# Split weight tiles held four deep, and two of them handed to the next stage

### What is the reference?

```python
def swiglu(h, w1, w3, w2):
    return (jax.nn.silu(h @ w1) * (h @ w3)) @ w2

def first_block(x, ...):
    for i in range(DEPTH):                       # DEPTH = 2
        h = swiglu(rmsnorm(x, norm_pre[i, 0]), ffn_w1[i, 0], ffn_w3[i, 0], ffn_w2[i, 0])
        x = x + 0.5 * rmsnorm(h, norm_post[i, 0])
        h = rmsnorm(x, norm_pre[i, 1])
        h = s5_mixer(h, ...) if i == 0 else conv_mixer(h, ...)
        x = x + rmsnorm(h, norm_post[i, 1])
        h = swiglu(rmsnorm(x, norm_pre[i, 2]), ffn_w1[i, 1], ffn_w3[i, 1], ffn_w2[i, 1])
        x = x + 0.5 * rmsnorm(h, norm_post[i, 2])
    return x

def second_block(x, c, ...):
    for layer in range(DEPTH):
        sh1, sc1, g1, sh2, sc2, g2 = jnp.split(silu(c) @ ada_w[layer] + ada_b[layer], 6, axis=-1)
        h = x * (1.0 + sc1) + sh1
        y = retention(h, ...) if layer == 0 else nsa(h, ..., *shared)
        x = layer_norm(ALPHA * x + g1 * y, ...)
        h = x * (1.0 + sc2) + sh2
        y = peer(h, ...)      # product keys, top 16 of 16384 experts for each of 8 heads
        x = layer_norm(ALPHA * x + g2 * y, ...)
        if layer == 0:
            shared = nsa_shared_kv(...)
    return x
```

### What does the change do?

`parts` grows from four halves to eight, so four split tiles are held. A stage begins with its first two tiles split (`AHEAD = 2`), splits tile f + 2 where it split tile f, and at its end splits the first two tiles of the next stage; the entries split nothing any more. `entering_products` waits for both of its tiles at once, and takes the low parts of both in the same pass as the high parts, where the second tile's low part had a pass of its own at the end. To make room, `k.other` now shares the memory of `k.pickT`, and a scratch area for DMA descriptors is set to 1024 bytes.

```diff
-HALVES = 4
+HALVES = 8
+AHEAD = 2
...
     def split_hi(self, act, n, i=0, halves=(0, 1)):
         act.wait_ge(self.landed[n % RING], 16 * (n // RING + 1) + 16 * i)
         for half in halves:
-            if not known(i) or n >= 2:
+            if not known(i) or n >= HALVES // 2:
 
                 act.wait_ge(self.used, 2 * n + half - HALVES + 1 + 2 * RING * i)
...
         def _(act):
             norm.squares(act, 0)
-            k.w.split_hi(act, last + 1)
             norm.squares(act, 1)
...
         def _(act):
-            for n in range(done, 2):
-                k.w.split_hi(act, first + n)
             for kc in range(KC):
                 act.wait_ge(s["e_turned"], self.banks(kc))
...
             for cols in IN_HALVES:
                 v.tensor_scalar(k.tmp[:, 1, cols], k.x[:, 1, cols], inv, None, ALU.mult).then_inc(s["e_normed"], 1)
-            k.w.split_lo(v, first)
             for kc in range(KC):
...
         for f in range(n):
             if after and f >= 2:
                 after(act, f - 2)
-            if f >= done_hi:
-                k.w.split_hi(act, first + f)
-        if ahead and not leave:
-            k.w.split_hi(act, first + n)
+            if f + AHEAD < n + ahead:
+                k.w.split_hi(act, first + f + AHEAD)
         if after:
             for f in range(max(n - 2, 0), n):
                 after(act, f)
...
         if opens(kc):
             k.w.wait_split(pe, n, half)
+            k.w.wait_split(pe, n + 1, half)
         pe.wait_ge(s["e_hi"], kc + 1)
-        pe.matmul(high(0), of(0, kc, 0), k.hT[:, 0, kc, :], start=kc == 0, stop=False)
-        pe.matmul(high(0), of(0, kc, 1), k.hT[:, 0, kc, :], start=False, stop=False)
-        if opens(kc):
-            pe.wait_ge(k.w.hi_done, 2 * (n + 1) + half + 1)
-        pe.matmul(high(1), of(1, kc, 0), k.hT[:, 0, kc, :], start=kc == 0, stop=False)
-    for kc in range(KC):
-        pe.wait_ge(s["e_lo"], kc + 1)
-        last = pe.matmul(low(0), of(0, kc, 0), k.hT[:, 1, kc, :], start=False, stop=kc == KC - 1)
-        if closes(kc):
-            last.then_inc(k.w.used, 1)
-        pe.matmul(low(1), of(1, kc, 0), k.hT[:, 1, kc, :], start=False, stop=False)
-    for kc in range(KC):
-        if opens(kc):
-            k.w.wait_split(pe, n + 1, kc // (KC // 2))
-        last = pe.matmul(high(1), of(1, kc, 1), k.hT[:, 0, kc, :], start=False, stop=kc == KC - 1)
-        if closes(kc):
-            last.then_inc(k.w.used, 1)
+        for t in range(2):
+            pe.matmul(high(t), of(t, kc, 0), k.hT[:, 0, kc, :], start=kc == 0, stop=False)
+            pe.matmul(high(t), of(t, kc, 1), k.hT[:, 0, kc, :], start=False, stop=False)
+    for t in range(2):
+        for kc in range(KC):
+            pe.wait_ge(s["e_lo"], kc + 1)
+            last = pe.matmul(low(t), of(t, kc, 0), k.hT[:, 1, kc, :], start=False, stop=kc == KC - 1)
+            if closes(kc):
+                last.then_inc(k.w.used, 1)
...
         def ending(eng, split, post, close, gate):
 
 
-            n = first + n_tiles - 2
+            def next_stage(n, half):
+                if ahead:
+                    split(eng, first + n_tiles + n, 0, (half,))
             post(items - 1, (items - 1) % BODY)
-            split(eng, n, 0, (0,))
+            next_stage(0, 0)
             if close:
                 close(items - 1, (items - 1) % BODY)
-            split(eng, n, 0, (1,))
-            split(eng, n + 1, 0, (0,))
+            next_stage(0, 1)
+            next_stage(1, 0)
             gate()
-            split(eng, n + 1, 0, (1,))
+            next_stage(1, 1)
...
         @block.gpsimd
         def _(pool):
-            beside.lo_parts(pool, 0, HELD)
-            k.w.split_lo(pool, extra)
+            beside.lo_parts(pool, AHEAD, HELD + AHEAD)
...
+        k.other = k.pickT[:, 0:2, :]
...
-        k.other = sb("other", [P, 2, T])
...
-    nc = bacc.Bacc("TRN2", target_bir_lowering=False, num_devices=1)
+    nc = bacc.Bacc("TRN2", target_bir_lowering=False, num_devices=1, dynamic_dma_scratch_size=1024)
```

More of the change, by code:

```diff
@@ L1099, in _ @@
             act_first(act)
+        for m in range(done, AHEAD):
+            k.w.split_hi(act, first + m)
         for f in range(n):
@@ L1115, in tile @@
         def tile(f, j, i):
-            if not known(f) or f >= done:
-                k.w.split_lo(v, first + j, i)
+            k.w.split_lo(v, first + AHEAD + j, i)
+        for m in range(done, AHEAD):
+            k.w.split_lo(v, first + m)
         if beside:
             for f in range(n):
-                if f >= done:
-                    k.w.split_lo(v, first + f)
+                if f + AHEAD < n + ahead:
+                    k.w.split_lo(v, first + f + AHEAD)
                 beside(v, f)
         else:
-            rounds(v, n, RING, tile)
-        if ahead and not leave:
-            k.w.split_lo(v, first + n)
+            rounds(v, n + ahead - AHEAD, RING, tile)
         if beside:
@@ L1535, in held_downs @@
     first = k.w.take(items)
+    k.w.split_to = first + items + AHEAD
     @block.sync
@@ L1560, in item @@
         def item(f, j, i):
-            k.w.split_lo(v, first + j, i)
+            k.w.split_lo(v, first + j + AHEAD, i)
             if known(f):
@@ L1681, in some @@
                 for _ in range(n):
-                    if at >= done:
-                        split(eng, first + at, 0)
+                    split(eng, first + at + AHEAD, 0)
                     work(eng, at, s)
                     at += 1
-            some(2 * ups)
+            for n in range(done, AHEAD):
+                split(eng, first + n, 0)
+            some(2 * ups - AHEAD)
             post(0, 0)
@@ L1697, in splits_beside @@
                 some(per - 1)
[L1698 to L1706, removed]
+            ending(eng, split, post, close, gate)
+            for n in range(2):
+                work(eng, at + n, s)
         def splits(eng, split, post, done, close, gate):
@@ L1714, in splits @@
                 close(0, 0)
+            for n in range(2 * ups, 2 * ups + AHEAD):
+                split(eng, first + n, 0)
             def one(g, j, i):
@@ L1726, in one @@
                 for u in range(1, per):
-                    split(eng, steady + j * per + u, turns(i))
+                    split(eng, steady + AHEAD + j * per + u, turns(i))
             rounds(eng, items - 2, BODY, one)
[L1729 to L1736, removed]
+            ending(eng, split, post, close, gate)
         @block.scalar
@@ L1769, in _ @@
                 splits(act, k.w.split_hi, item, done_hi, close if paired else None, gate)
[L1770 to L1773, removed]
+            load_root_table(k, act)
         @block.vector
@@ L1819, in gated_mlp, with ffn @@
             leave.leave(s, block, first + n_tiles - 1)
-def ffn(k, i, j, entry, leave, early=(), beside=None, ahead=1, paired=True):
+def ffn(k, i, j, entry, leave, early=(), beside=None, ahead=AHEAD, paired=True):
     factor = (lambda f, j: k.other[:, j % 2, :]) if paired else (lambda f, j: k.ps[:, 4 + j % 4, T:2 * T])
@@ L2123, in after @@
             act.activation(at.u[:, f, :], k.ps[:, 4 + f % 4, 0:T], ACT.Copy).then_inc(s["stored"], 1)
-        splitting(k, block, first, KC, after, entry=entry)
+        splitting(k, block, first, KC, after, entry=entry, ahead=AHEAD)
         to = chunks.rearrange("p (c j) q -> p c j q", j=4)
@@ L2258, in low @@
                 v.tensor_tensor(k.hT[:, 1, g, :], at.y[:, g, :], k.hT[:, 0, g, :].bitcast(F32), ALU.subtract)
[L2260 to L2263, removed]
+            for g in range(groups):
                 low(g)
@@ L2320, in s5 @@
     s5_gate(k, uT, yT)
-    project_rows(k, ahead=1, late=row_loads(k, "post01"), entry=GivenEntry(k, yT), leave=leave)
+    project_rows(k, ahead=AHEAD, late=row_loads(k, "post01"), entry=GivenEntry(k, yT), leave=leave)
 def s5_gate(k, uT, yT):
@@ L2348, in sigmoid @@
                 act.activation(uT[:, f, :], k.ps[:, 4 + f % 4, 0:T], ACT.Sigmoid, bias=col(k, "s5_b_glu", f)).then_inc(s["stored"], 1)
-            for f in range(done, KC):
+            for f in range(KC):
                 if f >= 2:
                     sigmoid(f - 2)
-                k.w.split_hi(act, first + f)
-            k.w.split_hi(act, first + KC)
+                k.w.split_hi(act, first + f + AHEAD)
             sigmoid(KC - 2)
@@ L2365, in gate @@
                 v.tensor_tensor(yT[:, f, :], yT[:, f, :], uT[:, f, :], ALU.mult).then_inc(s["gated"], 1)
-            for f in range(done, KC):
-                k.w.split_lo(v, first + f)
+            for f in range(KC):
+                k.w.split_lo(v, first + f + AHEAD)
                 if f >= 3:
                     gate(f - 3)
-            k.w.split_lo(v, first + KC)
             gate(KC - 3)
@@ L2418, in conv @@
     with stage(k, names + Entry.sems + " " + MOD_SEMS + LEAVE_SEMS) as (s, block):
-        entry.enter(s, block, first, done)
+        entry.enter(s, block, first, k.w.split_before(first))
```

(49 more changed lines are left out.)

65 lines of the change are left out of this document (20 added, 45 removed).

### What did one profiled run look like?

The page is one execution under the profiler, slowest core; times in us unless marked ns, Lnnn a source line. Parts: engine busy times, 40 slices in busy tenths (PEclk is TensorE's granted clock), DMA queues, the critical chain, the costliest instruction groups (busy, mean ns, idle before and its releaser), DMA issues. The chain is left out here.

```text
span 3211.0 us, 59443 instructions
## 1 busy us (share of the span) xinstructions
PE 3098.7 (97%) x19128; PEld 2723.7 (85%) x19128; DVE 2317.2 (72%) x4672; ACT 1796.7 (56%) x3825; POOL 1264.8 (39%) x1334
## 2 busy tenths in 40 slices
PE   8999999999899999999999999998899999999998
PEld 7988888888788877999988888888589998888886
DVE  8977799998899563696855666675769695566666
ACT  6554655557755554556644555555655674455554
POOL 3224121224322004189865333311407996533332
PEclk9998999999999999999999999999999999999999
DMA  5551687984287554453355555555054426555554
GB/s 190 180 168 34 223 338 277 324 333 162 73 314 298 174 174 148 150 177 125 115 193 189 185 192 186 191 174 173 4 178 163 144 84 197 185 192 186 190 188 164
DMA packets 162731, 589.06 MB, mean 183 GB/s; under 512 B 18564, under 2 KB 19204, under 8 KB 162312
## 3 DMA queue, kind: packets, MB, share of 16 engines
q1 hardware_dynamic: 143984, 520.90, 47.9%
q10 hardware_dynamic: 18584, 66.13, 5.8%
HBM read 585.90 MB, written 1.06 MB: 183 GB/s over the span
## 5 line engine op out<-in xcount | busy, mean ns | idle before, releaser
L146 DVE TENSOR_TENSOR parts<-ring,parts 128x512 fp32r<-128x512 f32 x1660 | 1162.3, 726 | 385.1 <-ACT parts L141 367.6
L141 ACT ACTIVATE parts<-ring 128x512 fp32r<-128x512 f32 x1922 | 1155.3, 627 | 466.2 <-PE ps L335 358.8
L335 PE MATMUL ps<-parts,gatedT 128*128 128x512 f32 x4152 | 981.9, 390 | 2.9 <-DVE parts L146 1.6
L335 PEld LDWEIGHTS ps<-parts,gatedT 128*128 128x128 f32 x4152 | 777.4, 188 | 162.0 <-issue 4.6
L335 PE MATMUL ps<-hT,parts 128*128 128x256 f32 x5928 | 756.7, 286 | 17.1 <-DVE parts L146 10.4
L1206 PE MATMUL ps<-hT,parts 128*128 128x512 f32 x2144 | 766.6, 397 | 3.5 <-DVE parts L146 3.2
L335 PEld LDWEIGHTS ps<-hT,parts 128*128 128x128 f32 x5928 | 727.0, 192 | 28.0 <-DVE parts L146 16.3
L1810 POOL TENSOR_TENSOR gatedT<-acted,iota 128x256 fp32r<-128x256 f32 x224 | 194.8, 869 | 1152.2 <-PE ps L335 602.5
L1209 PE MATMUL ps<-hT,parts 128*128 128x256 f32 x2144 | 555.9, 280 | 0.0
L146 POOL TENSOR_TENSOR parts<-ring,parts 128x512 fp32r<-128x512 f32 x262 | 335.3, 1297 | 390.5 <-ACT parts L141 389.4
L1206 PEld LDWEIGHTS ps<-hT,parts 128*128 128x128 f32 x2144 | 397.9, 188 | 87.6 <-DVE parts L146 4.8
(11 more groups left out here) (402 smaller groups left out, 2723.2 us busy)
## 6 DMA issues: line engine op xcount, KB each, us to landing
ring<-wts SPq DMA_DIRECT2D x961, 512.0 KB, 3.8
big<-mod_wts ACTq DMA_DIRECT2D x112, 512.0 KB, 5.1
big<-rows SPq DMA_DIRECT2D x15, 512.0 KB, 5.4
big<-mod_bias ACTq DMA_DIRECT2D x14, 512.0 KB, 4.4
big<-mod_rows SPq DMA_DIRECT2D x4, 512.0 KB, 4.8
big<-peer_keys SPq DMA_DIRECT2D x2, 1024.0 KB, 4.8
x<-x_in SPq DMA_DIRECT2D x1, 1024.0 KB, 5.1
big<-s_bc SPq DMA_DIRECT2D x4, 256.0 KB, 5.4
```

The source lines that it names most:

```text
L141: act.activation(self.part(n, half, 0), self.raw(n, half), ACT.Copy).then_inc(self.hi_done, 1)
L146: v.tensor_tensor(self.part(n, half, 1), self.raw(n, half), self.part(n, half, 0).bitcast(F32), ALU.subtract).then_inc(self.lo_done, 1)
L335: last = pe.matmul(out, a(x), b(y), start=start and x + y == 0, stop=stop and x == 1)
```

### How fast was the old version?

| what | value |
|---|---|
| time, median of three runs | 3214.05 us (3213.57 to 3215.02) |
| profiled execution, span | 3211.0 us |
| VectorE (DVE) busy | 2317.2 us, 72% |
| ScalarE (ACT) busy | 1796.7 us, 56% |
| GpSimd (POOL) busy | 1264.8 us, 39% |
| mean granted TensorE clock | 0.989 of full speed |
| weight tiles loaded | 961, 512 KB each; 183 GB/s over the span |

### What happened to the run time?

Change in run time: -1.4%.

The changed kernel takes 3170.87 us (median of four runs, 3169.10 to 3172.88) against 3214.53 us for the kernel before beside it: 43.7 us less, a ratio of 0.9863 with a 95% interval of 0.9851 to 0.9875. The profiled span goes from 3211.0 to 3167.3 us.

A forecast was written before the change was run, and what follows sets the result against it. TensorE was taken as the bound, busy 3098.7 of 3211.0 us. From 3214 us, 19 for split-tile waits and 3 for column waits came off and 3 for stage ends went on: 3195 us, range 3182 to 3209.

The forecast's parts named there:

- the lead inside a stage: Within a stage the split leads by two more tiles; TensorE hardly waits there, so worth nearly nothing.
- the listed idle time: TensorE's 112.3 us idle, mostly short waits; only those for split tiles or for columns delayed by weight splitting could be won.
- Where the waits sit: Most of the 25.1 us of TensorE's waits for split tiles, 28 pieces, were put at the starts of stages.
- The share removed: Of TensorE's 25.1 us of waits for split tiles, 75% was taken as removed, 19 us.
- The entries' columns: Entering products' waits for their columns, 5.6 and 3.6 us, shrink as one tile's splits move away: 3 of 9.2 us.
- The charge at the ends: Splitting the next stage's second tile at a stage's end delays evacuations and gates: 3 us added.

### Why was the prediction wrong?

The forecast was 3195 us, with a range of 3182 to 3209, and the kernel takes 3170.87 us. The direction was right; the gain of 43.7 us is more than twice the 19 us forecast. Two steps failed: the lead inside a stage was put at nothing, and the listed idle time was taken for all that could be won.

**The main cause.** Each stage now splits every weight tile two tiles earlier relative to TensorE, all through the stage, and four held tiles give the room for it. In the programs of ScalarE and VectorE, copies of TensorE's finished sums, which wait for TensorE, or side work stand between two splits. Before, one such detour used up what TensorE had in hand: in retention's row stage ScalarE's split began at 1154.37 us, behind four copies that began at 1152.45 us, and TensorE stood still until 1155.80 us. The 12 matmuls of one tile of that stage take about 2.74 us (12 x 0.23 us), so by this estimate a lead of two tiles covers a detour of some 5 us. With the depth of four and the old order the kernel took 3210.31 us, a ratio of 0.9991 (0.9982 to 1.0001). With two tiles handed over at every boundary but the old lead inside ten stages it took 3179.31 us, and with the lead begun late in the four feed-forward stages 3179.07 us: by the medians, 8.4 and 8.2 us more than with the change whole. By their stage times these two give back 10.4 and 9.3 us, 19.7 of the 33.0 us that those fourteen stages had gained (at most 3.4 us of it clock). In the other stages (the convolution, retention's core, the expert layers) no run took the lead away; there the cause is read from the waits that are gone.

**Where the waits sit.** The prediction put most of the 25.1 us of waits for split tiles at the starts of stages, as waits for the second tile, and called the lead inside a stage "worth nearly nothing". This step failed: placed by the products done before them, only 5.2 us are waits for one of a stage's first two tiles, 4.8 us are for the third tile of a column stage, and 15.1 us for later ones. Two tiles in hand do not spare TensorE the wait for the third either: with two handed over and the old lead these waits came back, at 0.76 us in four column stages and 1.73 us in a fifth. The list of waits gives a sum, a count and a longest piece, not a place; "28 pieces of at most 2.7 us" fitted one tile's split (2 x 626 + 2 x 691 ns) and I took the fit for the place. In the timeline TensorE waited 0.87 us some 17 us into a feed-forward stage, behind a step of side work on VectorE, and 0.68 us at each of three column groups of retention, behind ScalarE's copies of the sums.

**The share removed.** 75% of 25.1 us, 19 us, was assumed. Nearly all went: 0.6 us is left.

**What the list does not count.** The sum took the listed idle time as all there was to win. Idle time fell by 28.9 us and the span by 43.7, so 14.8 us of "busy" TensorE went too, the largest part of the 24.7 us that the forecast was short. Three things are in it. First, a matmul is drawn 0.39 us long but the next one starts 0.23 us after it, so each wait hides about 0.16 us (some 4 us for the 26 waits that went). At a column group of retention the pause from start to start was 1.06 us, 0.84 more than the usual 0.23 (from unrounded times), where the list has 0.68. Second, a long wait was followed by half clock. The windows of the start of retention's row stage, into which no split tile was handed before, then of the rest of it (length, busy time of PE, PEld, DVE, ACT, POOL, then granted clock, DMA share, GB/s), before:

```profile
1127.00:1134.00 7.00, 5.25 (x16) 4.20 (x17) 3.42 (x6) 3.45 (x6) 0.00 (x0) 0.76 0.46 142
1134.00:1224.10 90.10, 87.21 (x386) 71.29 (x384) 54.76 (x75) 46.10 (x77) 0.00 (x0) 1.00 0.54 176
```

and after:

```profile
1105.80:1112.00 6.20, 6.10 (x27) 5.07 (x28) 4.29 (x7) 4.32 (x8) 0.00 (x0) 1.00 0.76 268
1112.00:1196.70 84.70, 83.84 (x375) 69.49 (x373) 51.87 (x72) 43.89 (x74) 0.00 (x0) 1.00 0.54 179
```

In the first of them TensorE did 16 matmuls in 7 us; after the change 27 in 6.2 us. After the wait of 2.5 us the granted clock fell to the level of 1.2 GHz from 1130.2 to 1133.6 us, and eight matmuls came 0.43 us apart in place of 0.23: 1.6 us that no wait shows. The same followed the wait of 2.7 us for the second tile of the kernel's first stage, where the clock was at that level from 20.8 to 24.2 us. The wait, and the window around it before and after:

```profile
20.14 8.11 PE L335 MATMUL ps<-hT,parts 128*128 128x256 f32 x53 [2.71 <-DVE parts L146]
...
14.00:45.00 31.00, 26.43 (x187) 24.90 (x187) 24.24 (x58) 19.47 (x37) 9.61 (x8) 0.94 0.42 138
...
14.00:38.10 24.10, 24.10 (x186) 23.42 (x186) 23.10 (x57) 19.57 (x40) 7.69 (x8) 1.00 0.61 194
```

Third, the slowly fed entering products (those of a stage's first two tiles) count as busy. Undoing their new order alone gives 3173.06 us, with about 4 us more in the five column stages with a norm entry and 3.0 us more of busy time (3086.9 us). By these estimates the three make up 10 to 11 of the 14.8 us; the rest is not placed.

The Trainium skill, in Perfetto Trace Analysis, Identifying the Most-Contended Engine, says that matmul busy share is not a good measure of how close TensorE is to its roofline, because matmuls are pipelined. This trace agrees: TensorE is 97% busy before and after, and its busy time fell by 14.8 us for the same 19128 matmuls. The same page, under Optimization Strategy, says that consistent bubbles can mean too few buffers. Here the buffers alone left 23.0 of the 25.1 us of waits; they had to be filled by a new order.

**The entries' columns.** A gain of 3 us of 9.2 was assumed where the entering products wait for their columns. The list gives 0.9 us: 5.6 went to 4.7, and 3.6 stayed.

**The charge at the ends.** 3 us were charged for evacuations and gates delayed at the end of a stage. A cost of about that size is there, but in another place: in each of the two expert layers the down products of the kept experts begin 2.0 us later behind the products ahead of them, by the starts of TensorE's matmuls. In the list this is two more pieces of idle time that waited for nothing the profile shows, before and after:

```profile
PE ps L335 <- issue: 4.3, 2, 3.9
...
PE ps L336 <- issue: 7.8, 4, 3.9
```

The timeline after, at the first of the two:

```profile
1544.54 2.55 POOL L147 TENSOR_TENSOR parts<-ring,parts 128x512 fp32r<-128x512 f32 x2 [2.53 <-ACT parts L142]
1547.04 0.62 POOL L1550 TENSOR_TENSOR gatedT<-big,iota 128x256 fp32r<-128x256 f32 x1
1547.74 1.06 POOL L1552 TENSOR_TENSOR gatedT<-big,gatedT 128x256 fp32r<-128x256 f32 x1
...
1548.90 3.42 PE L336 MATMUL ps<-parts,gatedT 128*128 128x512 f32 x14 [1.82 <-issue]
```

GpSimd now splits the last tile handed over (2.55 us) ahead of the activations that the product needs. This is read from the trace; no run took it away.

**What stays open.** 6.2 us of the first feed-forward stage's 10.4 are not in the run with the late lead. By an estimate from the trace before, that run did not bring back these: the wait of 2.71 us for the second tile (with the hidden 0.16 us), about 1.7 us of half clock behind it, and two waits of 0.87 and 0.43 us in the second half of the stage, with 0.16 us hidden in each. No run parts them; depth alone gives 2.6 us there. The 3.9 us of retention's core, where TensorE's waits for GpSimd's splits of 2.27 and 0.54 us are gone, were not taken apart by a run. Handing over one tile in place of two at the norm entries took 3176.81 us with the old entering products, against 3173.06 with two, and the intervals overlap. The new order with room for two tiles only was not tried.

### What carries over to other kernels?

Where an engine prepares operands for TensorE between other duties of its program, count the lead in the program (how many tiles ahead the preparing instruction stands), not the buffers: a deeper buffer is not filled by a program that still comes to the next tile behind an evacuation (a copy of TensorE's finished sums). Before pricing a list of waits by its total, look up in the timeline where a few of its pieces stand, and add to each what a pipelined row hides: the overlap of the last matmul (0.16 us here) and the half clock behind some of the long ones. At the one boundary without a norm entry that was tried, one prepared tile was enough: retention's row stage took 90.9 us with one and with two.

### What did the runs show of the hardware that was not expected?

A wait of 2.5 us cost another 1.6 us: TensorE had begun again at 1128.75 us, and its granted clock was at half from 1130.2 to 1133.6 us. Not every such wait was followed by this: after one of 2.27 us that ended at 1264.91 us the clock stayed whole (1.00 from 1224.1 to 1297.6 us).

VectorE's split, 691 ns in the median, took 2.29 us for two at 379 us, while GpSimd was working on its own operands from 378.95 us on; the slowest single split took 1530 ns. After the change a pair took 2.29 us again at 368.51 us, with GpSimd at work from 368.50 us. At 386.98 us before, it was GpSimd that was slow: VectorE's two splits took 1.28 us, and the operation that GpSimd began at 387.13 us took 1.60 us, against 0.61 us at 378.95 us. Why one or the other is held up these runs do not show.
